# VectorE makes some weight low parts around two layer norms, and two gate pieces are loaded early

## What was changed

At the first layer norm, pieces 64 and 65 get their low parts from VectorE, 64 behind the third tile's norm and 65 behind the last transposed low part; GpSimd goes on with piece 66. Gate pieces 0 and 1 (80 and 81) are loaded at m = 226 and 228 of the expert stage, and their high and low parts are made at m = 235 to 239. All low parts of the gate move from GpSimd to VectorE, woven with the final sums. The gate's low parts, the sigmoid and the read-back of the output embedding get other places in memory, and that read-back is issued later. In the last piece pair of both projections TensorE takes tiles 0 and 1 through the first piece before the second.

```diff
--- before.py
+++ after.py
@@ -141,7 +141,7 @@
 
     plew = at("ple_weights", [128, 2, D], f32, 0)
     ples = at("ple_out_early", [128, 3, D], f32, 16 * KB)
-    pleo = at("ple_out", [128, 3, D], f32, 4 * KB)
+    pleo = at("ple_out", [128, 3, D], f32, 128 * KB)
     graw = at("gate_w_raw", [128, 2, KP, CW], f32, 100 * KB)
     ghi = at("gate_w_hi", [128, 2, KP, CW], f32r, 68 * KB)
     ln2 = at("ln2_gain_bias", [128, 2, D], f32, 160 * KB)
@@ -150,8 +150,8 @@
     dec2 = at("out_decode_T", [128, KT, 2 * TS], f32r, 116 * KB)
     pnat = at("ple_tokens", [128, 3, PLE], f32, 44 * KB)
     pT = at("ple_T", [128, 2, N], f32, 60 * KB)
-    glo = at("gate_w_lo", [128, 2, KP, CW], f32r, 128 * KB)
-    gsig = at("gate_sigmoid", [128, 3, CW], f32, 144 * KB)
+    glo = at("gate_w_lo", [128, 2, KP, CW], f32r, 4 * KB)
+    gsig = at("gate_sigmoid", [128, 3, CW], f32, 20 * KB)
 
     qkv_s = at("qkv_decode", [TS, 3 * DA], f32, 96 * KB)
     qs = at("q_T_decode", [128, HEADS, TS], f32, 108 * KB)
@@ -387,6 +387,7 @@
         DECODE_AT = {**U_AT, **W_AT}
         GELU_AT = 114
         FOLD_AT = 242
+        GATE_AT = 226
         ROOT_AT = 250
 
         block = ctx.enter_context(nc.Block())
@@ -563,19 +564,25 @@
                 if RAW_BEFORE[m] >= 0:
                     sp.wait_ge(vd_used, RAW_BEFORE[m] + 1)
                 sp.dma_start(vrl[RAW_SLOT[m]][:, :], v_rows[:, m // 2, m % 2, :]).then_inc(v_raw[RAW_SLOT[m]], 16)
+                if m in (GATE_AT, GATE_AT + 2):
+                    k = (m - GATE_AT) // 2
+                    load_piece(w_gate, k, 80 + k, k, W_GATE)
                 if m == FOLD_AT:
                     sp.wait_ge(d_free, 128)
                     sp.dma_start(xd2[0:TS, :], ydec[TS:128, :]).then_inc(fold_in, 16)
                     sp.dma_start(ln2[:, 0, :], ln2_g.rearrange("a d -> (a d)").partition_broadcast(128)).then_inc(ln2_in, 16)
                     sp.dma_start(ln2[:, 1, :], ln2_b.rearrange("a d -> (a d)").partition_broadcast(128)).then_inc(ln2_in, 16)
 
-            sp.wait_ge(al_ok, NK)
-            for k in range(2):
-                load_piece(w_gate, k, 80 + k, k, W_GATE)
+            sp.wait_ge(vd_used, PIECES)
+            for k in (2, 3):
+                load_piece(w_gate, k, 80 + k, k % 2, W_GATE)
             sp.dma_start(pleo[:, 1:3, :], yp_v).then_inc(ple_back, 16)
             sp.dma_start(pleo[0:TS, 0, :], ys_v).then_inc(ple_back, 16)
             for c in range(4):
-                load_chunk(w_gate, c, 80 + c * PPC, 2 if c == 0 else 0, (2, 2, 2, 1) if c == 0 else (1, 1, 1, 1), W_GATE)
+                if c == 0:
+                    copies(4)
+                else:
+                    load_chunk(w_gate, c, 80 + c * PPC, 0, (1, 1, 1, 1), W_GATE)
             copies(16 * NB - copied[0])
             for c in range(3):
                 sp.wait_ge(fin_ok, c + 1)
@@ -607,7 +614,9 @@
 
             lows(0, 2)
             pool.wait_ge(w_lo_ready, DVE_LOW)
-            lows(DVE_LOW, 80 - DVE_LOW)
+            lows(DVE_LOW, 64 - DVE_LOW)
+            pool.wait_ge(w_lo_ready, 66)
+            lows(66, 14)
 
             def pe_row(i):
                 j = PE_ROWS[i]
@@ -647,9 +656,6 @@
             for m in range(PIECES):
                 if m in DECODE_AT and DECODE_AT[m] + DSLOT < 128:
                     decode_row(DECODE_AT[m] + DSLOT)
-            pool.wait_ge(vd_used, PIECES)
-            pool.wait_ge(xd_ok, 1)
-            lows(80, 16, W_GATE)
 
 
         @block.scalar
@@ -956,11 +962,12 @@
                 if m == 0:
                     act.wait_ge(u_free, len(VEC_ROWS))
                 A(vhi[HI_SLOT[m]][:, :], vrl[RAW_SLOT[m]][:, :], ACT.Copy).then_inc(vh_ok, 1)
+                if m in (GATE_AT + 9, GATE_AT + 11):
+                    k = (m - GATE_AT - 9) // 2
+                    hi(80 + k, k, W_GATE)
                 if m == ROOT_AT:
                     layer_norm_root(3)
             layer_norm_root(4)
-            hi(80, 0, W_GATE)
-            hi(81, 1, W_GATE)
             transposed_hi(2, 0, 8)
             layer_norm_root(5)
             transposed_hi(2, 8, 12)
@@ -1018,11 +1025,11 @@
                 V.tensor_scalar(att[:, h, TS:N].rearrange("p (t c) -> p t c", t=2), PS[:, 0:2, 384:512], 1.0, None,
                                 ALU.mult).then_inc(s_po, 1)
 
-            def low(pc):
+            def low(pc, bufs=W_MAIN):
                 slot = pc % 2
                 dve.wait_ge(w_hi_ready, pc + 1)
-                V.tensor_tensor(wlo[:, slot, :, :], raw[:, slot, :, :], whi[:, slot, :, :].bitcast(f32),
-                                ALU.subtract).then_inc(w_lo_ready, 1)
+                r_, h_, l_ = (b[:, slot, :, :] for b in bufs)
+                V.tensor_tensor(l_, r_, h_.bitcast(f32), ALU.subtract).then_inc(w_lo_ready, 1)
 
             V.memset(zbuf[:, :, 0:2], 0.0).then_inc(z_pad, 1)
             transposed_lo(0)
@@ -1301,7 +1308,10 @@
             transposed_lo(1, 0, 4)
             last_sums(2)
             layer_norm(2, 2, ln1, False)
+            dve.wait_ge(w_lo_ready, 64)
+            low(64)
             transposed_lo(1, 4, 12)
+            low(65)
 
 
 
@@ -1574,6 +1584,9 @@
                     decode_op(DECODE_AT[m])
                 if m in decode_norm:
                     decode_norm[m]()
+                if m in (GATE_AT + 11, GATE_AT + 13):
+                    dve.wait_ge(w_lo_ready, 80)
+                    low(80 + (m - GATE_AT - 11) // 2, W_GATE)
 
             dve.wait_ge(first_sums_mm, 1)
             sums = [[PS[:, b, :] for b in OUT_BANKS[t]] for t in range(2)]
@@ -1589,9 +1602,8 @@
             centre(5, 2, sums[1])
             finish(2)
             transposed_lo(2, 8, 12)
-            dve.wait_ge(ple_back, 32)
-
-            for c in range(3):
+
+            def final_sums(c):
                 dve.wait_ge(gsum_a, c + 1)
                 V.tensor_tensor(gsig[0:TS, 0, :], gsig[0:TS, 0, :], PS[TS:128, 4 * (c % 2), :], ALU.add).then_inc(gsum_d, 1)
                 dve.wait_ge(sig_ok, c + 1)
@@ -1604,6 +1616,13 @@
                     r = TILES[t][1]
                     m = V.tensor_tensor(out_tile(t)[:, cc], out_tile(t)[:, cc], gsig[0:r, t, :], ALU.add)
                 m.then_inc(fin_ok, 1)
+
+            for p in range(2, 4 * PPC):
+                low(80 + p, W_GATE)
+                if p % PPC == 1:
+                    if p == PPC + 1:
+                        dve.wait_ge(ple_back, 32)
+                    final_sums(p // PPC - 1)
             dve.wait_ge(gsum_a, 4)
             V.tensor_tensor(gsig[0:TS, 0, :], gsig[0:TS, 0, :], PS[TS:128, 4, :], ALU.add).then_inc(gsum_d, 1)
             last = slice(3 * CW, 4 * CW)
@@ -1867,10 +1886,9 @@
                 pe.wait_ge(acc_free, 13 + h)
                 for k in range(PPC if h == 0 else 2):
                     token_piece(56 + h * 4 + k, k, 4 * h)
-            for t in range(3):
-                for k in (2, 3):
-                    m = token_piece(60 + k, k, 4, tiles=(t,))
-                if t < 2:
+            for t, k in ((0, 2), (1, 2), (0, 3), (1, 3), (2, 2), (2, 3)):
+                m = token_piece(60 + k, k, 4, tiles=(t,))
+                if k == 3 and t < 2:
                     m.then_inc(out_tile_mm, 1)
             for t in range(3):
                 pe.wait_ge(ln_ok, t + 1)
@@ -2095,10 +2113,9 @@
                 if p % PPC == 0 and c >= 2:
                     pe.wait_ge(sig_ok, c - 1)
                 token_piece(80 + p, p % PPC, 4 * (c % 2), W_GATE)
-            for t in range(3):
-                for k in (2, 3):
-                    m = token_piece(92 + k, k, 4, W_GATE, (t,))
-                if t < 2:
+            for t, k in ((0, 2), (1, 2), (0, 3), (1, 3), (2, 2), (2, 3)):
+                m = token_piece(92 + k, k, 4, W_GATE, (t,))
+                if k == 3 and t < 2:
                     m.then_inc(gate_tile_mm, 1)
 
 
```

## The program it belongs to

```python
q, k, v, z, gb = split_projection(h, w_in)             # 2048 -> 6144
att = combine_branches([... three dilated windows ...])
mixed = concat(att, gb * short_conv(z)) @ w_out         # 2048 -> 2048
h = layer_norm(DEEPNORM_ALPHA * h + mixed, ln1_g, ln1_b)
h = layer_norm(DEEPNORM_ALPHA * h + peer_ffn(h, peer_wq, sub_keys, peer_u, peer_v), ln2_g, ln2_b)
gate = jax.nn.sigmoid(h @ ple_gate)                     # 2048 -> 2048
return h + gate * (p @ ple_proj)
```

## Baseline

| what | value |
|---|---|
| time, median of 3 runs (lowest to highest) | 2431.74 us (2429.69 to 2433.61) |
| the profiled execution: its own time | 2427.03 us |
| its span in the profile | 2425.2 us |
| PE busy | 1875.7 us (77%) |
| DVE busy | 1724.6 us (71%) |
| POOL busy | 1045.3 us (43%) |
| DMA | mean 364 GB/s |

### Its profile

One profiled execution on the slowest core, in us unless ns is written; L12 is line 12 of the kernel. 1 busy time (PEld: TensorE's weight loads), 2 busy tenths in 40 slices (PEclk: granted clock), 3 DMA queues, 4 the chain that ended last, 5 costly groups with the idle time before them and its releaser, 6 DMA issues.

```text
span 2425.2 us, 27169 instructions
## 1 busy us (share of the span) xinstructions
PE 1875.7 (77%) x10395; PEld 1574.5 (65%) x10395; DVE 1724.6 (71%) x2394; ACT 944.1 (39%) x1603; POOL 1045.3 (43%) x458
## 2 busy tenths in 40 slices
PE   7999889889969964344233332499999999999898
PEld 6878767777859934344233322478888888888676
DVE  2655421532155998978899999899999899997623
ACT  3233222223223221111199996444444444444332
POOL 1000323324626528687866888222222344441164
PEclk9999899999979987667655555799999999999899
DMA  9998999887988979899999999799999999999568
GB/s 350 396 390 327 394 362 391 345 352 269 355 314 319 325 305 396 352 421 421 421 390 373 407 421 419 293 388 413 415 416 413 348 402 393 412 389 328 205 247 297
DMA packets 131827, 883.62 MB, mean 364 GB/s; under 512 B 19026, under 2 KB 20626, under 8 KB 55604
## 3 DMA queue, kind: packets, MB, share of 16 engines
q1 hardware_dynamic: 76404, 479.23, 51.8%
q0 software_dynamic: 55296, 402.68, 40.8%
HBM read 871.28 MB, written 141.63 MB: 418 GB/s over the span
## 4 chain that ended last, share of the span: by engine, by line
PE 38%; issue 24%; DMA 13%; POOL 12%; DVE 11%; ACT 2%; SPq 0%; POOLq 0%; ACTq 0%; DVEq 0%
PE psum L1638 11%; PE psum L1640 11%; PE psum L1639 11%; POOL expert_rows L633 6%; DMA expert_rows<-in_peer_u,experts 5%; DVE expert_rows L1439 5%; POOL w_lo L601 4%; DMA w_raw<-in_w_in 3%; POOL gate_w_lo L601 2%; DMA v_raw<-in_peer_v 2%; DMA ansposed_expert_rows<-in_peer_u,experts 2%; PE psum L2007 1%; DVE w_lo L1024 1%; DVE expert_rows L1505 1%; ACT w_hi L664 1%
## 5 line engine op out<-in xcount | busy, mean ns | idle before, releaser
L633 POOL DMA_INDIRECT expert_rows<-in_peer_u,experts x238 | 468.1, 1967 | 182.8 <-DVE expert_rows L1439 112.2
L601 POOL TENSOR_TENSOR w_lo<-w_raw,w_hi 128x2048 fp32r<-128x2048 f32 x54 | 253.8, 4702 | 577.5 <-ACT w_hi L664 577.5
L1439 DVE SCALAR_TENSOR_TENSOR expert_rows<-expert_rows,x_tokens 128x2048 f32<-128x2048 f32 x174 | 393.6, 2290 | 47.4 <-DMA expert_rows<-in_peer_u,experts 44.7
L958 ACT ACTIVATE v_hi<-v_raw 128x1024 fp32r<-128x1024 f32 x256 | 271.6, 1061 | 356.0 <-DMA v_raw<-in_peer_v 327.4
L1638 PE MATMUL psum<-v_hi,gate_matrix_hi 128*128 128x512 f32 x1024 | 399.8, 390 | 5.2 <-DVE v_lo L1571 5.1
L1640 PE MATMUL psum<-v_hi,gate_matrix_lo 128*128 128x512 f32 x1024 | 398.5, 389 | 0.0
L1639 PE MATMUL psum<-v_lo,gate_matrix_hi 128*128 128x512 f32 x1024 | 398.4, 389 | 0.0
L1571 DVE TENSOR_TENSOR v_lo<-v_raw,v_hi 128x1024 fp32r<-128x1024 f32 x256 | 310.9, 1225 | 51.3 <-ACT v_hi L958 50.7
L664 ACT ACTIVATE w_hi<-w_raw 128x2048 fp32r<-128x2048 f32 x80 | 153.1, 1914 | 326.7 <-PE psum L1640 180.1
L1962 PE MATMUL psum<-one_hot_first_gated,one_hot_second 128*128 128x128 f32 x448 | 108.6, 420 | 169.6 <-ACT one_hot_first_gated L859 166.4
L641 POOL DMA_INDIRECT expert_rows<-in_peer_v,experts_decode x64 | 140.2, 2190 | 200.1 <-DVE x_tokens L1514 186.2
(11 more groups left out here) (351 smaller groups left out, 3513.8 us busy)
## 6 DMA issues: line engine op xcount, KB each, us to landing
v_raw<-in_peer_v SPq DMA_DIRECT2D x256, 512.0 KB, 8.6
out<-in_state_attn_k SPq DMA_DIRECT2D x64, 1020.0 KB, 11.4
out<-in_state_attn_v SPq DMA_DIRECT2D x64, 1020.0 KB, 11.0
w_raw<-in_w_in SPq DMA_DIRECT2D x48, 1024.0 KB, 11.0
cache_part<-in_k_parts SPq DMA_DIRECT2D x40, 1024.0 KB, 10.3
cache_part<-in_v_parts SPq DMA_DIRECT2D x40, 1024.0 KB, 12.9
w_raw<-in_w_out SPq DMA_DIRECT2D x16, 1024.0 KB, 7.3
w_raw<-in_peer_wq SPq DMA_DIRECT2D x16, 1024.0 KB, 6.7
```

The source lines that it names most:

```text
L601: nc.gpsimd.tensor_tensor(l_, r_, h_.bitcast(f32), ALU.subtract).then_inc(w_lo_ready, 1)
L633: pool.indirect_dma_start(ring[slot_of(n)][:, :], None, u_tab, bass.IndirectOffsetOnAxis(idx_p[:, t - 1, j:j + 1], 0)).then_inc(u_in[slot_ ...
L958: A(vhi[HI_SLOT[m]][:, :], vrl[RAW_SLOT[m]][:, :], ACT.Copy).then_inc(vh_ok, 1)
L1439: V.scalar_tensor_tensor(out=g, in0=g, scalar=1.0, in1=tokens, op0=ALU.mult, op1=ALU.mult, accum_out=hdot[:, t, j:j + 1]).then_inc(u_free, 1)
```

## Expected

The prediction took a chain of single steps as the bound, TensorE waiting for layer norms and GpSimd's low parts. Its terms, 6.5 + 3.2 + 9.7 - 1.5, gave about 18 us less: 2413.5 us, range 2406.5 to 2422 us.

## Measured

Run time went down by 0.57%.

The changed kernel takes 2419.39 us (median of 9 runs, 2414.38 to 2425.47) against 2433.61 us (9 runs, 2425.66 to 2438.17): ratio 0.9943, 95% interval 0.9927 to 0.9958, or 14.2 us less. The profiled execution took 2415.48 us, its span is 2413.7 us.

The account below looks back on a forecast made before the run.

Parts of the forecast that it names:

- the two early loads: Near m = 226 of the expert stage: 2 MB more to load, 5 us if nothing hides it, taken as 1.5 us.
- the tile order at the first norm: Output projection's last piece pair: the new order should start the first layer norm about 1 us sooner.
- the order of TensorE's two waits in the gate: Gate: first wait 4.8 us, shrinking by 2.3 us; second wait 3.9 us, vanishing before the last piece.
- First layer norm: Norm 8.1 us shorter without GpSimd, 2.3 us paid for piece 64, start about 1 us sooner; net about 6.5 us.
- Second layer norm: At the second norm, one VectorE operation falls from 5.56 to 2.35 us: 3.2 us gained.
- Gate: TensorE's two waits for low parts shrink by 2.3 and 3.9 us, plus 3.5 us from faster clock: 9.7 us.
- The prediction's rival: Loads delay sample rows, VectorE falls behind, final sums hold back gate low parts: about 2438 us; over 0.2% slower, chance 0.03.

Follow-up runs that it names:

- the first norm's part alone: Kernel before plus only low parts of pieces 64 and 65 on VectorE and the output projection's new tile order; 2425.46 us, ratio 0.9975.
- the gate's part alone: Changed kernel with low parts 64 and 65 back on GpSimd and the output projection's old tile order, early gate loads kept; 2425.63 us, ratio 0.9972.

## Looking back

### Why the prediction was right, and which term was mis-sized

The forecast was 18 us less, with 2413.5 us in a range of 2406.5 to 2422 us; measured were 14.2 us less and 2419.39 us. Of the 5.9 us between the two times, 1.9 us lies in the kernel before, whose median over nine runs is 2433.61 us and was 2431.74 us over three. The direction and the main mechanism were right. The cost of the two early loads was not, and two smaller readings were off: the tile order at the first norm and the order of TensorE's two waits in the gate.

The main cause of the measured gain is that VectorE makes the low parts and GpSimd no longer works beside the layer norms and ahead of the gate's products: a VectorE operation of 2.35 us is no longer stretched to as much as 6.46 us, and a low part is there after 2.3 us and not 4.6 us. Measured inside the traces, the stretch around the first layer norm became 6.3 us shorter, the stretch from the second norm's statistics to the last sigmoid 13.8 us (about 4 us of it by the new tile order in the last piece pair), and the two early loads took about 5 us back. Each part alone was faster too: with the first norm's part alone the medians were 6.5 us apart, with the gate's part alone 6.3 us.

- **First layer norm: 6.5 us expected, 6.3 us measured.** The two VectorE operations of 6.36 and 6.46 us fell to 2.35 us each, and VectorE pays 2.28 us for one low part on the same path, as forecast. With this part alone the kernel took 2425.46 us against 2431.93 us (ratio 0.9975, interval 0.996 to 0.999), so the gain passes through the DMA-bound expert stage. The new tile order, which was to add 1 us, added nothing: with the old order put back the stretch took 73.71 us in place of 73.68 us. The order brought the first query product 2.2 us earlier, but as much went back behind it: TensorE waited 1.8 us for low parts there, and not at all with the old order. The load of the third query piece is late, as it now waits for VectorE's low part (it was issued at 706.68 us against 694.35 us before). Without the order's 1 us the forecast's own terms give 5.8 us (8.1 less 2.3; with it they add up to 6.8 us and not 6.5 us), so the close agreement is in part luck.
- **Second layer norm: 3.2 us expected, 3.2 us measured.** One VectorE operation fell from 5.56 to 2.35 us, and from the first tile's statistics to the first gate product it took 15.5 us in place of 18.7 us.
- **Gate: 9.7 us expected, 10.6 us measured.** The prediction took the two waits in the wrong order: the first was 3.9 us and the last 4.8 us, so 0.9 us more was to be had at the last piece. The first wait fell from 3.9 to 1.7 us and TensorE kept its upper clock level (2.4 GHz) behind it: 4.6 us (granted clock 0.79 before and 1.00 after from 2310 to 2320 us). At the last piece 6.9 us came back, the wait of 4.8 us and 2.1 us of slower products; with the old tile order put back 4.3 us of them were lost again, so the order is the larger share there and VectorE's faster low part gives the other 2.5 us. About 1.1 us was lost in the gate's first products, which stayed at the lower clock level (1.2 GHz, 0.43 us apart) for 5.3 us and not 3.2 us. This is not shown to be an effect of the change: with the gate as before and the first norm's part alone it lasted 5.7 us, and in the changed kernel with the old tile order 3.2 us.
- **The two early loads: 1.5 us expected, about 5 us measured. This is the step that failed.** The prediction had the right price on the table (2 MB at about 410 GB/s is 5 us) and took it that most of it would hide, without a reason. It does not: DMA had no room at that point even before the change (414 and 417 GB/s from 2180 to 2200 us). In the changed kernel the half rows of the value table queue behind the two loads, one landed after 17.3 us where the median is 8.7 us, and TensorE waited 3.4 us, with granted clocks of 0.81 and 0.85 in the slice of 10 us that holds the wait and in the next one. With the two loads issued about 78 us later, behind the last sample operation on value rows, this wait was gone, the 64 sample operations took 320.1 us in place of 325.2 us, the gate started as early, and the kernel took 2409.52 us (ratio 0.9901, interval 0.9883 to 0.9919). Over six traces the 64 operations took 324.6 to 325.7 us with the early loads and 319.6 to 320.9 us without.

The Trainium skill, in "DMA: Bandwidth & Descriptors", § Queues, rings and completion order, says that each DMA engine consumes the descriptors of one ring in ring order. The trace agrees: half rows issued behind the gate pieces on the same queue landed behind them (pieces at 2181.52 and 2192.17 us, the next half rows at 2184.38 and 2194.39 us).

The prediction's rival, that the loads, VectorE's new work and the final sums would make the kernel slower, was right on the loads only. VectorE's two early low parts start behind the last sample operation and delay none. Its low parts in the gate held nothing up: from the fifth piece on the high parts follow each other every 7.25 us before and after (before, two of them came 0.1 us later), and the sums got shorter, since GpSimd was no longer beside them (two additions of 128x512 took 5.69 us before, 1.28 us after).

With 5 us in place of 1.5 us, and the other terms as measured, the sum is 6.3 + 3.2 + 10.6 - 5 = 15.1 us, beside 14.2 us.

### What to carry to other kernels

When two engines slow each other and the work of one of them is on the path, take the work off the other, even if it then stands on the path itself: here 2.3 us paid on VectorE bought 8.1 us. A prefetch into a stretch where DMA is already full was paid in full here by what queued behind it; look at the GB/s of the slice where the load lands, and move it to the first slice with room. A reordering that fills a wait is worth the wait only where nothing later gives it back.

### What the runs showed of the hardware

VectorE's slowdown beside GpSimd depends, in these traces, on where its inputs lie. In the kernel before, two GpSimd subtractions ran from 2273.70 to 2284.77 us. A VectorE operation with two SBUF tensors, begun at 2274.81 us, took 5.56 us and not 2.35 us. The four operations right behind it, each with one tensor in PSUM and one in SBUF, took 1.41 us together, exactly as in the changed kernel with GpSimd idle (first before, then after):

```profile
2280.30 1.41 DVE L1011 TENSOR_TENSOR out_decode_T<-psum,out_decode_T 128x256 fp32r<-128x256 f32 x4
```

```profile
2279.37 1.41 DVE L1018 TENSOR_TENSOR out_decode_T<-psum,out_decode_T 128x256 fp32r<-128x256 f32 x4
```

The sizes look like taking turns, not like sharing: at the first layer norm the operation of 6.36 us is about 4.0 us longer than alone, and a GpSimd low part that had started 0.32 us ahead of it takes 4.5 us alone. The two low parts beside it took 11.03 us together, against 9.0 us alone: 2.0 us more, close to one VectorE operation of 2.35 us. The Trainium skill, in "SBUF — State Buffer", § SBUF: two separate sides, describes the port pair of the two engines as an exclusive lock for a whole instruction, taken by a VectorE operation with two SBUF inputs against a GpSimd operation that reads SBUF; the numbers here agree with it.
